# A two-block, four-layer forward pass in one program: constant matmuls ahead of each layer's transposes, with the first layer's set-up and the modulation slabs moved

## What was changed

A constant tile `warm` (a copy of a tile that holds ones, but for the first of every 64 columns) is multiplied by itself, n matmuls of 512 columns, into the PSUM region that the transposes overwrite next, before TensorE waits for the activations. In the stages s0 to s3, seven more are written to the first PSUM bank of the linear layer, after the transposes. Of the 48 `ada` units, the 4 ahead of f0 and the 4 after the attention of each of f0 and f1 move to the beginnings of s0, s1 and s2. In f0, TensorE's first work is the transposes for the layer; VectorE's rotary angles and small gate constants, ScalarE's work for them and for `csil` (the modulation's operand), and the `relvec` product are placed behind it. The second weight unit isn't loaded before `x` has landed, and GpSimd forms no low parts between the reciprocal root and the scaled activations of f0 and f1.

```diff
+BUSY = {"f0": 14, "f1": 12, "s0": 12, "s1": 20, "s2": 20, "s3": 36}
+ADA_BOUNDARIES = ("s0", "s1", "s2")
...
+        warm = sb("warm", [P, HALF], F32R)
...
-            def transposes(name, pieces):
+            def transposes(name, pieces, ready=None, busy=0):
                 ps = open_tmp(name).rearrange("p a b -> p (a b)")
+                keep_busy(ps[:, 0:HALF], busy)
+                if ready:
+                    pe.wait_ge(*ready)
...
+            def keep_busy(ps, n):
+                for _ in range(n):
+                    pe.matmul(ps, warm[:, 0:P], warm[:], start=True, stop=True)
...
-            def feature_major(name, src, kts=KT):
+            def feature_major(name, src, kts=KT, ready=None, busy=0):
...
+                                              for k in range(4 * h, 4 * h + 4) for i in range(NT)],
+                               None if h else ready, 0 if h else busy)
...
-            pe.wait_ge(S("small_landed"), 16 * 10)
+            pe.wait_ge(S("small_landed"), 16 * 9)
...
-            ps = open_tmp("relvec")
-            pe.wait_ge(S("rel_landed"), 32)
-            close_tmp(pe.matmul(ps[0:16, 0, 0:DIST], relT[:], onehot[:], start=True, stop=True), "relvec")
...
                 w = I["w_in"][L]
+                if L:
+                    ada(4)
                 if L == 0:
-                    pe.wait_ge(S("csil"), 1)
-                ada(4)
-                pe.wait_ge(S("f_scaled"), L + 1)
-                feature_major(f"f{L}hT", hs)
+                    pe.wait_ge(S("warm"), 1)
+                feature_major(f"f{L}hT", hs, ready=(S("f_scaled"), L + 1), busy=BUSY[f"f{L}"])
...
                 linear_tok(f"f{L}kv", w, K0, 256, hT)
+                if L == 0:
+                    ps = open_tmp("relvec")
+                    pe.wait_ge(S("rel_landed"), 32)
+                    close_tmp(pe.matmul(ps[0:16, 0, 0:DIST], relT[:], onehot[:], start=True, stop=True), "relvec")
+                    pe.wait_ge(S("csil"), 1)
                 ada(2)
...
-                ada(4)
                 pe.wait_ge(S("f_a"), L + 1)
                 feature_major(f"f{L}aT", hs[:, :, 0:HALF], 4)
...
             def mixed(name):
-                pe.wait_ge(S(f"{name}x"), 1)
-                feature_major(f"{name}hT", x)
+                if name in ADA_BOUNDARIES:
+                    ada(4)
+                feature_major(f"{name}hT", x, ready=(S(f"{name}x"), 1), busy=BUSY[name])
+                keep_busy(lin_ps[:, 0, :], 7)
...
             linear_feat("s0iq", w, 1280, hT)
+            ada_close()
...
             for n, unit in enumerate(units):
+                if n == 1:
+                    sp.wait_ge(S("x_landed"), 16)
...
             rstd("f0", row, one)
+            pool.wait_ge(S("f_scaled"), 1)
...
             rstd("f1", row, one, "f0out1")
+            pool.wait_ge(S("f_scaled"), 2)
...
-            act.wait_ge(*read_of("cols"))
-            act.activation(csil[:], colA[:, 120:128].unsqueeze(2).broadcast_to([P, KT, ADA_ROWS]), ACT.Silu
-                           ).then_inc(S("csil"), 1)
...
+            act.wait_ge(S("chunkmask"), 1)
+            act.copy(warm[:], chunkmask[:, 0:HALF]).then_inc(S("warm"), 1)
             for L in range(2):
                 if L == 0:
-                    for j in range(2):
-                        gate_bias(0, j)
                     squares("f0", (S("x_landed"), 16))
+                    high_parts(PARTS, 0)
+                    act.wait_ge(*read_of("cols"))
...
                 ins.then_inc(S("f_scaled"), 1)
-                ada()
+                if L:
+                    ada()
+                else:
+                    ps = full_tmp_of(dve, "cols")
+                    dve.tensor_copy(colA[:], ps[:, 0, 0:P])
+                    read(dve.tensor_copy(colB[:], ps[:, 0, P:P + 5 + 8 * KT]), "cols")
...
+                if L == 0:
+                    dve.wait_ge(S("posi_landed"), 16)
+                    dve.wait_ge(S("invf"), 1)
+                    step(dve.tensor_copy(posf[:], posi[:]))
...
                 dve.tensor_tensor(hs[:, :, 0:HALF], hs[:, :, 0:HALF], zs[:], ALU.mult).then_inc(S("f_a"), 1)
-                ada()
...
             ins.then_inc(S("s0x"), 1)
+            ada()
...
                 ins.then_inc(S(f"{after}x"), 1)
+                if after in ADA_BOUNDARIES:
+                    ada()
```

More of the change, by code:

```diff
@@ L377, in transposes @@
                 close_tmp(mm, name)
-            def feature_major(name, src, kts=KT):
+            def keep_busy(ps, n):
+                for _ in range(n):
+                    pe.matmul(ps, warm[:, 0:P], warm[:], start=True, stop=True)
+            def feature_major(name, src, kts=KT, ready=None, busy=0):
                 for h in range(kts // 4):
                     transposes(f"{name}{h}", [src[:, i, k * P:(k + 1) * P]
-                                              for k in range(4 * h, 4 * h + 4) for i in range(NT)])
+                                              for k in range(4 * h, 4 * h + 4) for i in range(NT)],
+                               None if h else ready, 0 if h else busy)
             slabs, closed = [0], [0]
@@ L854, in _ @@
             act.dma_start(posi[:], I["positions"].rearrange("b (i p) -> p (b i)", p=P),
-                          allow_slow_non_contiguous=True).then_inc(S("small_landed"), 16)
+                          allow_slow_non_contiguous=True).then_inc(S("posi_landed"), 16)
             act.dma_start(sinks[:], I["attn_sinks"].rearrange("l h -> (l h)").partition_broadcast(P)
@@ L969, in _ @@
                     high_of(f"f{L}hT{h}", 4 * h, [colA[:, 8 * L + k:8 * L + k + 1] for k in range(4 * h, 4 * h + 4)])
+                if L == 0:
+                    act.wait_ge(S("lb_max"), 1)
+                    act.activation(lbw[:, 0:2, :], lbw[:, 0:2, :], ACT.Exp).then_inc(S("lb_exp"), 1)
+                    act.wait_ge(S("lam_dots"), 1)
+                    act.activation(lams[:, 0:2], lams[:, 0:2], ACT.Exp).then_inc(S("lam_exp"), 1)
                 ahead(f"f{L}f")
@@ L984, in _ @@
                 read(act.activation(flat(qin), flat(ps), ACT.Silu), f"f{L}qh")
+                if L == 0:
+                    act.activation(csil[:], colA[:, 120:128].unsqueeze(2).broadcast_to([P, KT, ADA_ROWS]), ACT.Silu
+                                   ).then_inc(S("csil"), 1)
+                    for j in range(2):
+                        gate_bias(0, j)
+                    act.wait_ge(S("angles"), 1)
+                    act.activation(trig[:], ang[:], ACT.Sin).then_inc(S("trig"), 1)
                 ps = full_lin(f"f{L}kv")
@@ L989, in _ @@
                 read(act.mul(qkv[:, :, 0:HALF], ps, HD ** -0.5), f"f{L}q")
+                if L == 0:
+                    act.wait_ge(*read_of("relvec"))
+                    act.dma_start(scratch, relvec).then_inc(S("scratch_written"), 16)
                 for lv in range(1, LEVELS + 1):
@@ L1180, in _ @@
                               ).then_inc(S("levels_both"), 1)
[L1182 to L1227, removed]
             visited, folded = [0], [0]
@@ L1307, in _ @@
                            [colA[:, 8 * L + k:8 * L + k + 1] for k in range(4 * h, 4 * h + 4)])
+                if L == 0:
+                    dve.wait_ge(S("posi_landed"), 16)
+                    dve.wait_ge(S("invf"), 1)
+                    step(dve.tensor_copy(posf[:], posi[:]))
+                    for i in range(NT):
+                        for c in range(2):
+                            ins = dve.tensor_scalar(ang[:, i, c, :], invf[:], posf[:, i:i + 1], None, ALU.mult)
+                    step(ins)
+                    for c in range(2):
+                        ins = dve.tensor_scalar(angk[:, :, c, :], ang[:, :, c, :], 1.0 / TURN, 0.25 * c, ALU.mult, ALU.add)
+                    step(ins)
+                    step(dve.tensor_scalar(angk[:], angk[:], ROUNDER, None, ALU.add))
+                    step(dve.tensor_scalar(angk[:], angk[:], -ROUNDER, None, ALU.add))
+                    for part in TURN_PARTS:
+                        step(dve.scalar_tensor_tensor(ang[:], angk[:], -part, ang[:], ALU.mult, ALU.add))
+                    step(dve.tensor_scalar(ang[:, :, 1, :], ang[:, :, 1, :], TURN / 4, None, ALU.add))
+                    dve.tensor_scalar(ang[:], ang[:], SIN_MAX, -SIN_MAX, ALU.min, ALU.max).then_inc(S("angles"), 1)
+                    step(dve.tensor_copy(lbw[:, 0:2, :], colA[:, 16:24].rearrange("p (l h) -> p l h", l=2)))
+                    step(dve.tensor_tensor(lbw[:, 2, :], lbw[:, 0, :], lbw[:, 1, :], ALU.max))
+                    dve.tensor_tensor(lbw[:, 0:2, :], lbw[:, 0:2, :], lbw[:, 2, :].unsqueeze(1).broadcast_to([P, 2, 4]),
+                                      ALU.subtract).then_inc(S("lb_max"), 1)
+                    dve.wait_ge(S("lb_exp"), 1)
+                    step(dve.tensor_tensor(lbw[:, 2, :], lbw[:, 0, :], lbw[:, 1, :], ALU.add))
+                    step(dve.reciprocal(lbw[:, 2, :], lbw[:, 2, :]))
```

(17 more changed lines are left out.)

## What the kernel has to compute

```python
def first_block(x, positions, norm_w, w_in, ...):
    for layer in range(2):
        h = rms_norm(x, norm_w[layer])
        proj = h @ w_in[layer]                      # 1024 x 5376
        (q, k, v, z_attn, q_h, f_h, i_h, g_h, gate_attn, gate_hgrn) = split(proj)
        a = sliding_window_attention(rope(q), rope(k), v, sinks) * silu(z_attn)
        o = hgrn2_recurrence(silu(q_h), kin(f_h), i_h, logf(f_h))
        b = norm(o) * silu(g_h)
        merged = sigmoid(gate_attn) * (a @ w_up_attn[layer]) + sigmoid(gate_hgrn) * (b @ w_up_hgrn[layer])
        x = x + merged @ w_out[layer]
    return rms_norm(x, final_norm_w)

def second_block(x, c, rel_bias, ada_w, ada_b, ...):
    mod = einsum('bd,lde->lbe', silu(c), ada_w) + ada_b[:, None]
    for i in range(2):
        sh_t, sc_t, g_t, sh_c, sc_c, g_c = split(mod[i], 6)
        h = x * (1.0 + sc_t) + sh_t
        y = dsa_mixer(h) if i == 0 else diff_mixer(h)
        x = layer_norm(ALPHA * x + (1.0 + g_t) * y, ...)
        h = x * (1.0 + sc_c) + sh_c
        y = square(relu(h @ w1[i])) @ w2[i]
        x = layer_norm(ALPHA * x + (1.0 + g_c) * y, ...)
    return x
```

## Where the time went without the edit

| what | before |
|---|---|
| median of 3 runs | 1339.19 us (1336.64 to 1339.91) |
| the profiled execution | 1346.1 us |
| its span | 1344.0 us |
| PE busy | 1131.1 us (84%) |
| POOL busy | 743.7 us (55%) |
| ACT busy | 550.8 us (41%) |
| DVE busy | 483.0 us (36%) |
| mean DMA rate | 165 GB/s, 221.58 MB |
| mean granted TensorE clock | 0.893 |
| the chain that ended last | PE 67%, DVE 14%, ACT 7%, DMA 4%, issue 3%, POOL 3% |

### Its profile

One profiled execution on the slowest core, in us unless ns is written; L12 is line 12 of the kernel. 1 busy time (PEld: TensorE's weight loads), 2 busy tenths in 40 slices (PEclk: granted clock), 3 DMA queues, 4 the chain that ended last, 5 costly groups with the idle time before them and its releaser, 6 DMA issues.

```text
span 1344.0 us, 15901 instructions
## 1 busy us (share of the span) xinstructions
PE 1131.1 (84%) x6584; PEld 954.6 (71%) x6584; DVE 483.0 (36%) x689; ACT 550.8 (41%) x749; POOL 743.7 (55%) x341
## 2 busy tenths in 40 slices
PE   2789698787796988879889699999698657999995
PEld 0778576656685766669678698888687446899894
DVE  3426633232457152323752511113600564301114
ACT  2455354323544363344442344344224432444441
POOL 1475362744464554646204487778457206588883
PEclk9899899897897988989857899999799668899997
DMA  7365333745461535475302366775287203456550
GB/s 282 119 248 190 128 124 114 243 176 178 177 238 65 188 105 208 147 245 157 126 0 66 99 230 231 278 261 180 92 302 272 88 0 126 153 181 195 175 174 32
DMA packets 101022, 221.58 MB, mean 165 GB/s; under 512 B 11360, under 2 KB 17878, under 8 KB 94806
## 3 DMA queue, kind: packets, MB, share of 16 engines
q1 hardware_dynamic: 95776, 210.29, 45.9%
q10 hardware_dynamic: 5174, 10.28, 2.1%
HBM read 219.48 MB, written 1.07 MB: 164 GB/s over the span
## 4 chain that ended last, share of the span: by engine, by line
PE 67%; DVE 14%; ACT 7%; DMA 4%; issue 3%; POOL 3%; ACTq 1%; POOLq 0%; DVEq 0%; SPq 0%
PE lin_ps L321 12%; PE lin_ps L322 11%; PE lin_ps L323 11%; PE tmp_ps L328 5%; PE tmp_ps L330 5%; PE tmp_ps L329 5%; PE tmp_ps L376 3%; PE lin_ps L328 3%; POOL wlo L805 3%; PE tmp_ps L419 2%; PE lin_ps L329 2%; PE lin_ps L330 2%; PE tmp_ps L516 2%; DMA ring<-in_b_w_in 2%; ACT whi L880 2%
## 5 line engine op out<-in xcount | busy, mean ns | idle before, releaser
L805 POOL TENSOR_TENSOR wlo<-ring,whi 128x1024 fp32r<-128x1024 f32 (+2 forms) x304 | 724.6, 2396 | 484.3 <-ACT whi L880 483.3
L880 ACT CAST whi<-ring 128x1024 fp32r<-128x1024 f32 (+2 forms) x304 | 312.6, 1035 | 534.2 <-PE lin_ps L323 244.2
L321 PE MATMUL lin_ps<-whi,hThi 128*128 128x512 f32 (+2 forms) x528 | 212.3, 402 | 27.2 <-POOL wlo L805 12.1
L322 PE MATMUL lin_ps<-wlo,hThi 128*128 128x512 f32 (+2 forms) x528 | 206.3, 391 | 0.0
L323 PE MATMUL lin_ps<-whi,hTlo 128*128 128x512 f32 (+2 forms) x528 | 205.9, 390 | 0.0
L328 PE MATMUL tmp_ps<-hThi,whi 128*128 128x256 f32 x520 | 149.5, 287 | 4.9 <-DVE hTlo L1517 4.9
L330 PE MATMUL tmp_ps<-hThi,wlo 128*128 128x256 f32 x520 | 148.7, 286 | 0.0
L329 PE MATMUL tmp_ps<-hTlo,whi 128*128 128x256 f32 x520 | 148.7, 286 | 0.0
L321 PEld LDWEIGHTS lin_ps<-whi,hThi 128*128 128x128 f32 x528 | 103.4, 196 | 60.1 <-issue 20.8
L328 PE MATMUL lin_ps<-hThi,whi 128*128 128x256 f32 x352 | 106.8, 303 | 30.2 <-POOL wlo L805 18.1
L323 PEld LDWEIGHTS lin_ps<-whi,hTlo 128*128 128x128 f32 x528 | 102.8, 195 | 20.8
(11 more groups left out here) (246 smaller groups left out, 1514.2 us busy)
## 6 DMA issues: line engine op xcount, KB each, us to landing
ring<-in_mlp_w SPq DMA_DIRECT2D x64, 1024.0 KB, 5.3
ring<-in_ada_w SPq DMA_DIRECT2D x48, 1024.0 KB, 5.5
ring<-in_w_in SPq DMA_DIRECT2D x40, 1024.0 KB, 5.3
ring<-in_b_w_in SPq DMA_DIRECT2D x12, 1024.0 KB, 5.7
ring<-in_w_out SPq DMA_DIRECT2D x8, 1024.0 KB, 5.2
ring<-in_a_w_in SPq DMA_DIRECT2D x6, 1024.0 KB, 5.8
ring<-in_w_up_hgrn SPq DMA_DIRECT2D x4, 1024.0 KB, 6.1
ring<-in_w_up_attn SPq DMA_DIRECT2D x4, 1024.0 KB, 9.8
```

Source lines behind the costliest of these rows:

```text
L321: pe.matmul(ps, xh, hi, start=first, stop=False, skip_group_check=True)
L322: pe.matmul(ps, xh, lo, start=False, stop=False, skip_group_check=True)
L805: pool.tensor_tensor(wlo[:, n % PARTS, :, 0:width], ring[:, u % RING, 2 * h:2 * h + 2, 0:width], whi[:, n % PARTS, :, 0:width].bitcast(F32 ...
L880: act.copy(whi[:, n % PARTS, :, 0:width], ring[:, u % RING, 2 * h:2 * h + 2, 0:width]).then_inc(S("high_formed"), 1)
```

## Timing with the edit

The edit saved 2.6% of the run time.

The changed kernel takes 1304.41 us (median of 4 runs, 1300.86 to 1311.13) against 1339.55 us for the kernel before on the same chip (4 runs, 1336.64 to 1342.23). The ratio is 0.9744, with a 95% interval of 0.9700 to 0.9788: about 35 us faster. The profiled execution took 1303.93 us, its span 1302.2 us, 41.8 us less than the span before.

The account below looks back on a forecast made before the run. Layer beginnings were taken as bound by a serial chain in which TensorE waits, then by its low clock. Terms of 19 + 14 - 6 + 3 + 8 = 38 us gained gave 1301 us, range 1284 to 1318.

Parts of the forecast that it names:

- The start: Beginning of f0: loading x first, with set-up behind the layer, gains 21 us, less 2 for set-up returning later.
- The four modulation units taken from behind the attention: After the attention of f0 and f1: without them the up projection starts about 7 us earlier, 14 us gained.
- The charge at s0, s1 and s2: Beginnings of s0, s1, s2: weights issued behind moved units, taken before the read-back, cost 2 us each, 6 us.
- f1's beginning: Beginning of f1: less is closed ahead of its modulation units, 3 us gained.
- The constant matmuls: Beginnings of f0 and s0 to s3: a high clock gains 10 us, less 2 where they end after data is ready.

## Review

### Why the prediction was right in its sum and where it was wrong

The forecast was 1301 us, and 1304.4 was measured, 35 us gained where 38 were forecast. The sum came out by errors that cancel, so its closeness is luck: one large term held, two gains were put far too high and a cost too low, and two gains were not in the sum or were put too low.

- **The start** was put at 21 us gained, less 2 given back. The first linear matmul came at 21.54 us in place of 43.51, 22.0 us earlier; at the modulation units ahead of the q projection (62.87 us in place of 82.19) 19.3 us of that were left. With the set-up order of before put back into the changed kernel, it took 1326.8 us, 22.4 us more by the medians and 19.8 by the ratios to the kernel before; in the profiles f0 has 16.9 of them, and most of the rest is s0, whose attention ran at a lower clock in that run. This is the main cause of the measured gain: work that the first layer doesn't need stood ahead of it, and GpSimd's low parts held VectorE's scalings up (5.58 us, 1.42 without). The run put the set-up order back as a whole, with the loads of the first weights beside `x`; its parts were not taken apart. This term held.
- **The four modulation units taken from behind the attention** were put at 7 us gained in each of two layers, less 2 us at each of s1 and s2 where they go. This step failed. From the attention's last group of eight products with the values to the end of the stage, f0 took 74.1 us in place of 77.4 and f1 73.9 in place of 77.8: 3.4 and 3.8 us gained, half of what was forecast. The wait for the up projection's weights does go away, but not all of it is gained: without the units ScalarE takes those weights ahead of the attention's last read-backs. In f0 it reads the last gate product back 2.7 us after that product's last matmul begins (201.14 to 203.82), and 0.3 us after it with the units there (198.91 to 199.18). With the units put back behind the attention the kernel took 1299.4 us, 5 us less and not more. In its profile f0 lost 4.2 us from that group on, but s1 and s2 were together 6.8 us shorter (385.4 against 392.2 us): their first linear matmuls came 2.0 and 1.1 us earlier, and, without units there, the constants reached up to the linear layers, which began at 1.00 in place of 0.50. That run also closed groups at other places, so the move's own price stays open; it is not the 10 us that the prediction put in.
- **The charge at s0, s1 and s2** was put at 2 us each. From the residual addition to the first linear matmul s0 became 6.9 us longer (13.0 to 19.9), s1 2.1 (14.8 to 16.9) and s2 1.3 (14.6 to 15.9): 10.3 us and not 6. In runs without units there it was 14.9 us at s1 and s2 and 13.0 at s0, so the units make this delay. The mechanism was the forecast one, ScalarE takes new weights ahead of the read-back; only s0's size was off, where a weight unit comes in several pieces and lands late (the third half unit at 553.71, while the transposes began at 545.92).
- **f1's beginning** was put at 3 us gained and gave 6.5 (21.5 to 15.0 us from the residual addition to the first linear matmul), since less is closed ahead of its units.
- **The constant matmuls** were put at 8 us: 1.5 and 1 us at a beginning, 10 us for the five beginnings named, less 2; five times 2.5 is 12.5, and the lower figure has no reason given. This step failed as well. Without them the changed kernel took 1307.9 us, 3.5 us more by the medians and 1.7 by the ratios, with overlapping intervals, and the profiled spans were equal at 1302.2 us. The prediction took it that constants ahead of the transposes, and at s0 to s3 seven behind them, keep the clock up until the linear layer. At f1, which it didn't count, and at s3 they do (granted clock 1.00 in the first microseconds). At f0, s0, s1 and s2 TensorE then waited 4.4, 9.4, 5.3 and 4.3 us without work, and the layer began at 0.50. The same change made this wait: the modulation units at s0 to s2 send the next weights in later, and these hold up the read-back; at f0 the second weight unit does, which is held until `x` has landed (ScalarE takes it at 17.19 us and reads the transposes back from 18.14). In the old order, with the constants as the only edit, the kernel gained about 8 us (ratio 0.9938), and s0, s1 and s2 began at 1.00. With the constants drawn out until the linear layer begins, the changed kernel's three layers began at 1.00 too, and s1 and s2 took 5.7 us less.
- **A gain that the prediction didn't see**: with four units fewer ahead of f0, no group of eight is complete between two levels of f0's recurrence, and its closing, which waits for VectorE there, moved to a cheaper place. From level to level f0 took 11.6 us in place of 17.3; f1's closing between levels stayed (20.3 before, 20.4 after). With f1's closing taken away in the same manner, f1 took 12.4 in place of 20.4 us at that place, so the closing is on the path; there f1 as a whole became 4.9 us longer all the same, since the units went to a place where they emptied the ring ahead of `w_out`. That kernel was 10.6 us slower by the medians, and the larger part of it in its profile is s0 (168.1 us against 160.4), whose attention ran at 0.60 in place of 0.80.

What is shown by runs: the start (17 us in the profiles, 20 to 22 by the whole times, of 35), that the constants give 3.5 us or nothing, and that the move of the units behind the attention, with its cost at s1 and s2, gives no large part. The rest is read from the two traces, and no run has its parts alone: f0's missing closing (5.7), the ends of f0 and f1 (3.4 and 3.8) and f1's beginning (6.5), against the 10.3 us later beginnings of s0 to s2. The profiles differ by 41.8 us and not by 35; 7.1 of these are s0's attention (51.6 us at 0.54, 44.5 at 0.80), which no run ties to the change.

### What to carry to other kernels

Before anything is done for TensorE's clock at a stage's beginning, follow the chain from the last busy matmul to the first real one: here filler was worth something only where it reached up to the real work or to within 2.6 us of it, and another part of the same change may open a gap behind it. Work that is needed late and stands early (set-up, side weights) is worth moving, but a side load moved into an idle stretch still takes ring slots, and here the price was paid by the first weights behind it (1.3 to 6.9 us later at s0 to s2) and by the read-back that ScalarE has behind them in its program. Where side work is grouped, moving one piece shifts the places at which groups are complete; count these places through before and after.

### What the runs showed of the hardware

- TensorE's clock in s0's attention (many small matmuls with waits between them) differed from profile to profile: 0.54 before, 0.80 in the changed kernel, 0.54 in the run with the longer constants, whose program there is the same. Where the units stand ahead of s0, s0 took 160 to 162 us with 0.76 to 0.80 there and 166 to 168 us with 0.54 to 0.60, and that is much of what blurs the small differences above. What decides it was not tried.
- The 0.50 and 1.00 at the stages' beginnings are the two levels, 1.2 and 2.4 GHz: matmuls of 256 columns start 0.21 us apart at the one and 0.12 at the other. Behind constants followed by 1.5 us (s3) or 2.6 us (f1) of waiting the layer began at the high one, behind 4.3 us and more at the low one. Without constants, s0 to s3 of the kernel before waited 2.3 to 2.6 us and had 0.50 to 0.60 in the first 4 us. The Trainium skill, page "TensorE: Matmul & The Clock Gate", Part 1, says that "the default state is throttled, and activity releases the throttle". The traces agree: at s1 the layer that began at 0.50 was at 0.12 us a matmul 4 us later, from 720.2 us on.
